# A two-layer transformer trunk: GpSimd computes the lower parts of six weight pieces in the first layer

## What was changed

DVE no longer computes the lower parts of pieces 12 to 17 (`N_POOL` to `N_POOL_END` - 1), twelve halves. POOL computes them, in the order of the pieces, after its load of the gain row and ahead of the dilated masks. A new semaphore, `pool_lo_ready`, counts them, and PE waits for it where a product's piece is one of the six; the counts on `lo_ready` for later pieces are lowered by twelve.

```diff
+N_POOL, N_POOL_END = N_NSAO, N_FFN0 + 2
...
+        pool_lo_ready = sem("pool_lo_ready")
...
             pool.wait_ge(kc_sum, 1)
             post_gain(1, norm_mix_post, 0)
 
+            for n in range(N_POOL, N_POOL_END):
+                piece = Piece(n)
+                for k in range(2):
+                    cols = slice(1024 * k, 1024 * k + 1024)
+                    pool.wait_ge(hi_ready, piece.halves(k + 1))
+                    pool.tensor_tensor(w_lo[:, piece.slot, cols], w_raw[:, piece.slot, cols],
+                                       w_hi[:, piece.slot, cols].bitcast(F32), ALU.subtract)\
+                        .then_inc(pool_lo_ready, 1)
 
             pool.wait_ge(pct_psum, 2)
...
             mask_pair_nsa(4)
-            split(12, (0,))
             cmp_probs(0)
             norm_nsa(3)
             mask_pair_nsa(5)
-            split(12, (1,))
-            split(13, (0,))
             rope(0, 9, stage_rot, 0, 8, 0)
...
             norm_nsa(14)
-            split(17, (0,))
...
             norm_nsa(15)
-            split(17, (1,))
             gain_post(1, 0)
...
+            def lower_part(p, k):
+
+                if N_POOL <= p.n0 < N_POOL_END:
+                    pe.wait_ge(pool_lo_ready, 2 * (p.n0 - N_POOL) + k)
+                else:
+                    pe.wait_ge(lo_ready, p.halves(k) - 2 * (N_POOL_END - N_POOL) * (p.n0 >= N_POOL_END))
...
-                            pe.wait_ge(lo_ready, p.halves(u // 2 + 1))
+                            lower_part(p, u // 2 + 1)
```

More of the change, by code:

```diff
@@ L1353, in _ @@
             mask_pair_nsa(6)
-            split(13, (1,))
             norm_nsa(5)
@@ L1358, in _ @@
             mask_pair_nsa(8)
-            split(14, (0,))
             rope(0, 10, stage_rot, 1, 8, 1)
@@ L1362, in _ @@
             mask_pair_nsa(9)
-            split(14, (1,))
             norm_nsa(8)
@@ L1368, in _ @@
             mask_pair_nsa(11)
-            split(15, (0,))
             cmp_scores(1)
@@ L1375, in _ @@
             mask_pair_nsa(13)
-            split(15, (1,))
             norm_nsa(12)
@@ L1379, in _ @@
             mask_pair_nsa(14)
-            split(16, (0,))
             norm_nsa(13)
             mask_pair_nsa(15)
-            split(16, (1,))
             norm_nsa(14)
-            split(17, (0,))
             def gain_post(b, m):
@@ L2063, in down @@
                     if m == 0:
-                        pe.wait_ge(lo_ready, pc.halves(2))
+                        lower_part(pc, 2)
                     for i in range(4):
```

## The program it belongs to

```python
for i in range(DEPTH):                       # DEPTH = 2
    a = rmsnorm(h, norm_mix_pre[i])
    m = nsa_mixer(a, ...) if i % 2 == 0 else dilated_mixer(a, ...)
    h = h + rmsnorm(m, norm_mix_post[i])
    f = swiglu(rmsnorm(h, norm_ffn_pre[i]), ffn_w_gu[i], ffn_w_down[i])
    h = h + rmsnorm(f, norm_ffn_post[i])

# nsa_mixer, the first layer: 16 heads of 64, three attention branches
# (compressed, selected, window), gated and added, then the output projection
o = jnp.sum(gates[..., None] * branches, axis=2)
return o.reshape(B, S, H * DH) @ w_o          # w_o is 1024 x 1024

def swiglu(h, w_gu, w_down):
    gu = h @ w_gu                             # 1024 x 5632
    g, u = gu[..., :D_FF], gu[..., D_FF:]
    return (jax.nn.silu(g) * u) @ w_down
```

## Where the time went without the edit

| | before |
|---|---|
| time, median of 3 runs (us) | 838.72 (838.66 to 838.76) |
| time of the profiled execution (us) | 839.03 |
| its span (us) | 837.3 |
| busy PE / DVE / ACT / POOL (us) | 820.8 / 515.8 / 460.0 / 48.4 |
| granted TensorE clock, share of full | 0.997 |
| PE busy from 100 to 140 us / from 140 to 145 us | 39.58 of 40 / 4.10 of 5 |
| DVE busy from 85 to 90 us / from 90 to 95 us | 4.83 of 5 / 4.86 of 5 |
| first / last of the 12 subtractions for pieces 12 to 17 starts at (us) | 88.02 / 151.99 |
| last rounding of a half of piece 17 by ACT starts at (us) | 150.90 |
| POOL's mask building (us from the span's start) | 132.64 to 174.93 |
| DVE multiplication 128x1024 at 101.54 us (POOL idle) / at 149.99 us (POOL building masks) | 1.23 / 1.27 us |

### Its profile

One profiled execution on the slowest core, in us unless ns is written; L12 is line 12 of the kernel. 1 busy time (PEld: TensorE's weight loads), 2 busy tenths in 40 slices (PEclk: granted clock), 3 DMA queues, 4 the chain that ended last, 5 costly groups with the idle time before them and its releaser, 6 DMA issues.

```text
span 837.3 us, 11469 instructions
## 1 busy us (share of the span) xinstructions
PE 820.8 (98%) x4354; PEld 658.1 (79%) x4354; DVE 515.8 (62%) x1078; ACT 460.0 (55%) x841; POOL 48.4 (6%) x119
## 2 busy tenths in 40 slices
PE   8999999999999999999999999999999999999996
PEld 7877575778888888877877888887777888888885
DVE  6956868786555555695455555556568864545444
ACT  7836777754444444564456556555557554444431
POOL 1000005840000000000000000000000000000000
PEclk9999999999999999999999999999999999999998
DMA  9956211256664566557534435362423666456601
GB/s 321 320 184 204 73 52 52 70 188 200 219 203 151 173 221 209 166 220 243 181 122 151 151 120 181 102 201 101 148 71 128 197 218 218 153 162 220 220 3 50
DMA packets 108902, 137.47 MB, mean 164 GB/s; under 512 B 6272, under 2 KB 92336, under 8 KB 108720
## 3 DMA queue, kind: packets, MB, share of 16 engines
q1 hardware_dynamic: 107760, 132.53, 47.7%
q0 software_dynamic: 992, 4.19, 1.4%
q10 hardware_dynamic: 96, 0.02, 0.0%
HBM read 134.64 MB, written 2.10 MB: 163 GB/s over the span
## 4 chain that ended last, share of the span: by engine, by line
PE 90%; DVE 6%; ACT 3%; issue 1%; POOL 0%; ACTq 0%; POOLq 0%; DVEq 0%
PE ps L1603 80%; PE ps L1612 7%; DVE w_lo L1106 2%; PE ps L1853 1%; PE ps L1826 1%; DVE xt_lo L1138 1%; ACT w_hi L619 1%; ACT xt_hi L628 1%; PE ps L1664 0%; DVE probs L1283 0%; ACT probs_b L791 0%; DVE h L1400 0%; PE ps L1865 0%; DVE h L1406 0%; ACT probs L791 0%
## 5 line engine op out<-in xcount | busy, mean ns | idle before, releaser
L1106 DVE TENSOR_TENSOR w_lo<-w_raw,w_hi 128x1024 fp32r<-128x1024 f32 x240 | 288.0, 1223 | 111.3 <-ACT w_hi L619 109.4
L1603 PE MATMUL ps<-w_hi,xt_hi 128*128 128x512 f32 x760 | 310.5, 409 | 1.7 <-DVE w_lo L1106 1.3
L1603 PE MATMUL ps<-w_hi,xt_lo 128*128 128x512 f32 x760 | 298.0, 392 | 0.0
L1603 PE MATMUL ps<-w_lo,xt_hi 128*128 128x512 f32 x760 | 297.1, 391 | 0.0
L619 ACT ACTIVATE w_hi<-w_raw 128x1024 fp32r<-128x1024 f32 x240 | 245.9, 1057 | 0.0
L1603 PEld LDWEIGHTS ps<-w_hi,xt_hi 128*128 128x128 f32 x760 | 143.5, 189 | 37.4 <-issue 9.6
L1603 PEld LDWEIGHTS ps<-w_hi,xt_lo 128*128 128x128 f32 x760 | 143.3, 189 | 31.2
L1603 PEld LDWEIGHTS ps<-w_lo,xt_hi 128*128 128x128 f32 x760 | 143.9, 189 | 25.1
L889 ACT ACTIVATE st_hi<-ps 128x256 fp32r<-128x256 f32 x40 | 15.4, 384 | 116.3 <-PE ps L1612 116.3
L1418 DVE TENSOR_TENSOR st_lo<-ps,st_hi 128x256 fp32r<-128x256 f32 x40 | 17.0, 425 | 74.5 <-ACT st_hi L889 74.3
L1603 PE MATMUL ps<-w_hi,st_hi 128*128 128x512 f32 x160 | 62.6, 391 | 0.0
(11 more groups left out here) (219 smaller groups left out, 801.0 us busy)
## 6 DMA issues: line engine op xcount, KB each, us to landing
w_raw<-in_ffn_w_gu SPq DMA_DIRECT2D x88, 512.0 KB, 4.9
w_raw<-in_dil_w_in SPq DMA_DIRECT2D x72, 512.0 KB, 4.7
w_raw<-in_ffn_w_down SPq DMA_DIRECT2D x44, 512.0 KB, 4.6
w_raw<-in_nsa_w_in SPq DMA_DIRECT2D x20, 512.0 KB, 7.6
w_raw<-in_nsa_w_o SPq DMA_DIRECT2D x8, 512.0 KB, 4.7
w_raw<-in_dil_w_o SPq DMA_DIRECT2D x8, 512.0 KB, 4.6
w_k<-in_nsa_cmp_wk SPq DMA_DIRECT2D x2, 1024.0 KB, 8.0
w_raw<-in_nsa_cmp_wv SPq DMA_DIRECT2D x2, 1024.0 KB, 11.3
```

Source lines behind the costliest of these rows:

```text
L1106: dve.tensor_tensor(w_lo[:, n.slot, c:c + 1024], w_raw[:, n.slot, c:c + 1024], w_hi[:, n.slot, c:c + 1024].bitcast(F32), ALU.subtract)\
L1603: ins = pe.matmul(o, s, m, start=start, stop=stop)
```

## Expected

PE was taken to bound the kernel, busy 39.58 of 40 us from 100 to 140 us. Gains of 1.1 + 0.2 + 0.1 less 0.2 made 1.2 us, so 838.72 became 837.5 us, range 836.6 to 838.8 us.

## Measured

Change in run time: +0.25%.

| | before | with the change |
|---|---|---|
| time, median of 10 runs each (us) | 839.11 (838.40 to 839.52) | 841.07 (840.34 to 841.86) |
| ratio of the times | | 1.0025, 95% interval 1.0017 to 1.0033 |
| time of the profiled execution / its span (us) | 839.03 / 837.3 | 841.50 / 839.7 |
| busy DVE / POOL (us) | 515.8 / 48.4 | 512.2 / 80.0 |
| idle PE from 85 to 102 us / 102 to 145 / 145 to 200 (us) | 1.50 / 1.32 / 1.44 | 3.29 / 1.35 / 1.39 |

The change makes the kernel 2.0 us slower, by 0.25%, and the interval leaves out a ratio of 1. DVE is relieved of twelve subtractions (14.7 us), but its busy time falls by 3.6 us only: an operation that is held up counts as busy.

A forecast was written before the change was run, and what follows sets the result against it.

The forecast's parts named there:

- what POOL's reads cost DVE: First-layer attention, in the run of DVE work before PE's wait: POOL's two-operand subtractions slow DVE, 0.2 us taken off the gain.
- The relief of PE's waits once DVE has less to do: PE's idle time caused by DVE between 84 and 153 us shrinks: 1.1 us at 92.05, 0.2 at 98.16, 0.1 before 140.90.
- POOL's lengths and deadlines: POOL's subtractions take 1.8 to 2.7 us each and come in time; tightest is piece 14, with 4.9 us to spare.
- the later masks cost nothing: Masks, moved to about 155 to 197 us, are wanted only in the second layer; no cost counted.
- The way to a slower time: DVE's masks and multiplications stretch by half beside POOL, or POOL's take over 5 us; PE waits some 3 us, 841 us; chance 0.11.

## Looking back

### Why the prediction was wrong

The forecast was 837.5 us, within 836.6 to 838.8 us; measured were 841.07 us.

**The main cause.** In the attention of the first layer POOL and DVE shut each other out. While POOL subtracts a half piece (2.35 us), a DVE operation that reads two tensors from SBUF doesn't finish: one of 0.42 us took 2.48 us, one of 0.21 us took 2.38 us. Both lie on the run of DVE work that PE waits for between 85 and 101 us. PE's idle time there rose from 1.50 to 3.29 us, and the kernel from 839.11 to 841.07 us. With the first two of the six pieces back on DVE the kernel took 838.91 us. With the lower parts of all six left out, so that neither POOL nor DVE subtracts for them and PE multiplies with the upper part instead, it took 838.22 us (before, on the same chip: 839.00 us). The Trainium skill, page "SBUF — State Buffer", section "SBUF: two separate sides", says the same as a rule: the ports that DVE and GpSimd share are "an exclusive lock, not a bandwidth split", taken for a whole instruction by the one that starts first, where a DVE operation has two SBUF inputs and GpSimd's reads SBUF. The traces here agree on each part: the hold ends at most 0.3 us behind the instruction that holds, subtractions cut into quarters shorten it, a POOL copy with one operand holds DVE, a POOL zero-fill that reads nothing does not, and DVE operations with an operand in PSUM pass.

**The step that failed** is the charge of 0.2 us for "what POOL's reads cost DVE". It was worked out as if POOL slowed DVE by a share: a DVE multiplication took 1.27 us instead of 1.23 us beside the mask building. But that building consists in the main of instructions of 0.29 us (80 of 84), and the runs showed that a hold lasts as long as the instruction that holds. Beside instructions of 2.35 us the same mechanism costs up to 2.2 us a time. The 1.27 us also told DVE's side alone. DVE's multiplication had begun first there, and the mask step behind it took 1.16 us instead of 0.29 us: the trace of the kernel before had the hold in POOL's rows. The prediction saw that the first subtraction falls at 85 to 87.5 us "inside the run that ends at PE's wait", and still priced it at 0.2 us. What it cost: PE's waits at 89.23 and 100.54 us (1.94 and 0.99 us) stand where there would be none, as the kernel with the lower parts left out has none at either place. The relief as measured is 0.78 us and the change still lost 1.96 us, so the term put at 0.2 us measured 2.7 us.

**The relief of PE's waits once DVE has less to do, foretold as 1.4 us** (1.1 at 92 us, 0.2 at 98 us, 0.1 at 141 us), was right in kind and too large. With the lower parts left out, on POOL too, the kernel gained 0.8 us. PE's wait of 1.30 us at 92 us fell to 0.18 us and the 0.20 us at 98 us went, as said. But ACT wasn't ready: waits of 0.21 and 0.26 us for its copies of the turned probabilities came in their place. The wait at 141 us, 0.92 us for ACT, stayed at 0.94 us, so that its 0.1 us came to nothing. Freeing one engine gave only as much as the next in line allowed.

**POOL's lengths and deadlines were right.** The estimate was 1.8 to 2.7 us for a subtraction; it took 2.35 to 2.39 us where nothing held it, and 3.25 us at most, behind a DVE multiplication. PE never waited for a lower part from POOL. The Trainium skill, "GPSIMD Engine Reference", section 3.1, has 4.5 us for a two-input addition of 2048 columns, which makes 2.25 us for 1024 by halving, an estimate; the trace agrees (2.35 us).

**That the later masks cost nothing was right.** They were built from 156.70 to 204.39 us, and in the kernel where only pieces 14 to 17 are POOL's, with the masks still late, the time was that of before (838.91 against 839.00 us). The forecast end, 197 us, was too early: it rests on an end of the building at 174.93 us in the kernel before, whose trace has it go on to 178.64 us.

**The way to a slower time** that the prediction named (chance of slower: 0.11) had POOL and DVE hinder each other until DVE's operations "stretch by half", for 841 us. The pair was right and the two new waits of PE, 1.94 and 0.99 us, come to its "some 3 us". But the operations were not stretched by half. They were held for the whole of POOL's instruction, to over five times their length, on two occasions that PE could not hide. That 841 us is so near the measured 841.07 us is in part luck.

**Most holds cost nothing.** Later in the attention, too, DVE was held: 0.92 us instead of 0.42 us at 128.70 us is one case. PE's idle time from 102 to 145 us is nevertheless 1.35 us against 1.32 us. Those eight subtractions are free, as the kernel with pieces 12 and 13 back on DVE shows by its time (838.91 us). They also gain nothing, since PE had next to nothing to win there.

### What to carry to other kernels

Before moving work from DVE to POOL, lay POOL's new instructions over DVE's timeline: every DVE operation with two tensors from SBUF that falls under one of them is to be priced at the rest of POOL's instruction (here 2.48 us for one of 0.42 us), not at a slowdown of some per cent. A slowdown seen beside short POOL instructions does not carry over to long ones, and it is to be read from both engines' rows: the one that came second shows the hold. Such a move escapes this cost where DVE works from PSUM or on single tensors, or where nobody waits. If it must fall in a tight stretch, shorter POOL instructions cost less: quarters left 0.64 us of a loss of 1.96 us, and copies of 1.03 us in place of the subtractions of 2.35 us, which is not the same work, left none.

### What the runs showed of the hardware that was not expected

- The hold is mutual. POOL's subtraction begun under a DVE multiplication took 3.25 us instead of 2.35 to 2.39 us.
- A POOL zero-fill of 1.81 us did not hold DVE: two DVE subtractions beside it took their usual 2.35 us together.
- A POOL copy of 1024 float32 columns took 1.03 us, less than half of the two-operand subtraction (2.35 us), and let go of DVE at its end: an operation of 0.42 us took 1.15 us and ended 0.28 us behind the copy.
- With POOL's work queued in quarters DVE got in between them, one operation at a time: three DVE operations of 0.22 to 0.29 us each took 0.72 to 0.76 us, and four POOL quarters together 2.8 us undisturbed and up to 3.8 us between DVE's.
